# Attention: the product of probabilities with values as two half-width matmuls

### What does this kernel compute?

```python
# block 1
p = jax.nn.softmax(logits, -1).astype(v.dtype)
return jnp.einsum('bthk,btkd->bthd', p, v_sel)
...
# block 2, MLA
p = jax.nn.softmax(s, axis=-1)
return jnp.einsum('bhqk,bkhd->bqhd', p.astype(v.dtype), v)
...
# block 2, dilated, for each of three patterns
o = jnp.einsum('nbhqk,nbkhd->nbqhd', (p / den).astype(v.dtype), vb)
```

### What was edited?

The stationary operand is cut at 64 queries. The first half is multiplied into partitions 0 to 63 of the output bank, the second into partitions 64 to 127, for each key block in turn. The moving operand is the same for both. The 560 products become 1120 matmuls; nothing else changes.

```diff
                         for c, v in enumerate(vs):
-                            ins = pe.matmul(obank[t % 2][:, h * HD:(h + 1) * HD],
-                                            pT[:, m % 2, p * w + c * P:p * w + (c + 1) * P], v,
-                                            start=(c == 0), stop=(c == len(vs) - 1))
+                            for a in range(0, P, HD):
+                                at = p * w + c * P + a
+                                ins = pe.matmul(obank[t % 2][a:a + HD, h * HD:(h + 1) * HD], pT[:, m % 2, at:at + HD], v,
+                                                start=(c == 0), stop=(c == len(vs) - 1))
                     ins.then_inc(summed, 1)
```

### Where does the old version spend its time?

The page is one execution under the profiler, slowest core; times in us unless marked ns, Lnnn a source line. Parts: engine busy times, 40 slices in busy tenths (PEclk is TensorE's granted clock), DMA queues, the critical chain, the costliest instruction groups (busy, mean ns, idle before and its releaser), DMA issues. The chain is left out here.

```text
span 1503.8 us, 20161 instructions
## 1 busy us (share of the span) xinstructions
PE 1288.5 (86%) x7568; PEld 1030.9 (69%) x7568; DVE 703.1 (47%) x1271; ACT 462.1 (31%) x1011; POOL 421.1 (28%) x358
## 2 busy tenths in 40 slices
PE   7997789949999439899999999999888948999782
PEld 6776467839999329778989978788676844554440
DVE  5797773634343474763762636673124351111112
ACT  4542343223233144443242243433222311111110
POOL 5355211211010205312423324134323302332213
PEclk9999779959999769999999999999989968999996
DMA  7300350169996422301221303322113489999995
GB/s 265 112 0 1 129 208 31 42 245 379 373 387 249 131 88 77 113 1 32 87 71 71 112 30 112 115 64 77 56 58 115 184 356 364 418 419 419 419 385 184
DMA packets 65285, 262.33 MB, mean 174 GB/s; under 512 B 8456, under 2 KB 18312, under 8 KB 52384
## 3 DMA queue, kind: packets, MB, share of 16 engines
q1 hardware_dynamic: 54176, 233.73, 40.5%
q0 software_dynamic: 9216, 21.00, 4.0%
q10 hardware_dynamic: 1792, 6.29, 1.2%
HBM read 242.04 MB, written 29.43 MB: 181 GB/s over the span
## 5 line engine op out<-in xcount | busy, mean ns | idle before, releaser
L1703 POOL TENSOR_TENSOR block_w_lo<-block_w,block_w_hi 128x512 fp32r<-128x512 f32 x96 | 130.4, 1361 | 219.8 <-ACT block_w_hi L1681 219.8
L241 PE MATMUL dil_bank<-block_w_hi,xT_hi 128*128 128x512 f32 x288 | 116.8, 406 | 4.3 <-PEq L830 4.3
L2380 PE MATMUL e_gu<-e_w,e_xT 128*64 128x256 f32 x896 | 105.8, 390 | 15.3 <-DMA e_w<-in_gu 14.6
L1681 ACT ACTIVATE block_w_hi<-block_w 128x512 fp32r<-128x512 f32 x96 | 60.4, 631 | 182.9 <-PE dil_bank L243 117.5
L242 PE MATMUL dil_bank<-block_w_lo,xT_hi 128*128 128x512 f32 x288 | 115.0, 399 | 0.0
L243 PE MATMUL dil_bank<-block_w_hi,xT_lo 128*128 128x512 f32 x288 | 114.9, 399 | 0.0
L2380 PEld LDWEIGHTS e_gu<-e_w,e_xT 128*64 128x64 f32 x896 | 63.9, 140 | 48.9 <-DMA e_w<-in_gu 16.5
L241 PEld LDWEIGHTS dil_bank<-block_w_hi,xT_hi 128*128 128x128 f32 x288 | 77.6, 269 | 8.8 <-issue 4.7
L242 PEld LDWEIGHTS dil_bank<-block_w_lo,xT_hi 128*128 128x128 f32 x288 | 77.8, 270 | 4.0
L243 PEld LDWEIGHTS dil_bank<-block_w_hi,xT_lo 128*128 128x128 f32 x288 | 77.6, 269 | 4.3
L2442 DVE TENSOR_TENSOR e_prod<-e_sg,e_gu 128x128 f32<-128x128 f32 x32 | 9.2, 287 | 140.4 <-ACT e_sg L2473 140.4
(11 more groups left out here) (506 smaller groups left out, 3116.1 us busy)
## 6 DMA issues: line engine op xcount, KB each, us to landing
e_w<-in_gu SPq DMA_DIRECT2D x44, 2048.0 KB, 18.0
e_w<-in_dn SPq DMA_DIRECT2D x48, 1024.0 KB, 19.9
block_w<-in_w_dil SPq DMA_DIRECT2D x9, 2048.0 KB, 8.1
block_w<-in_w_out SPq DMA_DIRECT2D x4, 2048.0 KB, 9.0
block_w<-in_w_gates SPq DMA_DIRECT2D x4, 2048.0 KB, 9.0
w_t<-in_w_in_t SPq DMA_DIRECT2D x12, 512.0 KB, 3.5
slot_rows<-blank SPq DMA_DIRECT2D x12, 512.0 KB, 6.3
slot_rows<-e_y ACTq DMA_DIRECT2D x16, 384.0 KB, 8.9
```

Of the source, the lines that this page charges most:

```text
L241: pe.matmul(out, lhs[0], rhs[0], start=first, stop=False)
L1681: act.activation(wh[:, j % RING, 0:width[i]], k.w[:, slot, c, 0:width[i]], ACT.Copy).then_inc(hi_ready, 1)
L1703: pool.tensor_tensor(wl[:, j % RING, 0:width[i]], k.w[:, (q0 + i) % 2, c, 0:width[i]], wh[:, j % RING, 0:width[i]].bitcast(F32), ALU.subtr ...
L2380: ins = pe.matmul(gubank[t % 2][g * S:(g + 1) * S, 0:2 * FG], xT[t % 2][:, turned_at(c):turned_at(c) + S], w1_piece(slot.of[t], w, 2 * FG) ...
```

### How long did it take before?

| what | value |
|---|---|
| time, median of 3 | 1508.91 us (1508.77 to 1510.16) |
| span of the profiled execution | 1503.8 us |
| TensorE matmul (PE) busy | 1288.5 us, 86% |
| TensorE weight load (PEld) busy | 1030.9 us, 69% |
| VectorE (DVE) busy | 703.1 us, 47% |
| ScalarE (ACT) busy | 462.1 us, 31% |
| matmuls | 7568 |
| products at L894 | 160 in dsa, 160 in mlaatt, 240 in dilatt |

### Did it help?

The edit saved 0.67% of the run time.

| | before | after |
|---|---|---|
| time, median of 5 | 1508.91 us (1503.54 to 1511.78) | 1499.01 us (1498.39 to 1499.46) |
| ratio, 95% interval | | 0.9933 (0.9916 to 0.9950) |
| span of the profiled execution | 1503.8 us | 1496.9 us |
| matmul (PE) busy | 1288.5 us | 1280.5 us |
| weight load (PEld) busy | 1030.9 us | 1007.6 us |

The kernel is faster by 9.9 us, 0.7%. The forecast was 21 us.

A forecast was written before the change was run, and what follows sets the result against it. TensorE was taken to bound the attention stages, its products held by weight loads. Saving 0.035 to 0.055 us on each of 560 products gives 20 to 31 us, counted as 21 us: 1488 us predicted, range 1475 to 1511 us.

The forecast's parts named there:

- What bounds the attention stages: Three attention stages: TensorE bound, busy 43.04 of 44.00 us in the MLA stretch; products held by weight loads, about 0.11 us each.
- Two half loads side by side: Attention products: the two column halves load side by side, so a pair costs 0.055 to 0.075 us instead of 0.11.
- The prediction's aside: Attention products: if half loads follow one another, nothing changes; within 0.2% was given 0.11.
- The sum: Attention products: 20 to 31 us saved before discounts, of which 21 us was counted.
- gross term: Attention products: 0.035 to 0.055 us saved on each of 560, 20 to 31 us.
- The discounts: First stage, waiting for copies, gives perhaps half its share; each batch's last matmul keeps its latency; 21 us counted.
- The rival: Attention products: matmul with load has a floor, at 0.08 us a pair takes 0.16; about 1537 us; slower given 0.14.

### Why was the prediction half right?

**What bounds the attention stages: right.** TensorE was said to be the bound, with weight loads and not columns as its limit. After the change the pair of half-width matmuls that replaces one trace row of before (an f32 product of the program is two such rows) takes 0.059 us instead of 0.11 us, though each of the two halves takes all the moving columns. Nearly all that the attention stages gained came out at the end: 10.8 us in the trace, 9.9 us in the median. Waits for VectorE's copies grew only little in the dilated stage, from 0.5 us (2 times) to 2.0 us (9 times) ahead of the products.

**Two half loads side by side: right.** This was read from a stretch of the experts where four 64-column loads ended within 0.20 us. In the changed kernel the loads start in pairs, 0.059 us from pair to pair. With the same half-width products ordered so that neighbours use the same half, loads start singly at the same spacing for most of a batch, sixteen take 0.83 us instead of 0.55 us, and the kernel took 1511.72 us instead of 1499.01 us. The prediction's aside, that half loads one after another would change nothing, holds as well: two in a row on one half take 0.116 us, the whole load 0.11 us. The Trainium skill says in "TensorEngine Tiling (Array Packing)", Key Properties, that different tiles can load weights and multiply in parallel. The trace agrees, with its pairs.

**The sum: its gross term was right, a term was missing.** The prediction put 0.035 to 0.055 us for each of 560 trace rows and settled on 21 us. The bursts gave about 0.052 us a row, 29 us. The step that failed is the cost of going from one use of the array to the other, which the sum put at nothing without a reason. It is the main cause of the shortfall: **each change between whole-width and half-width use of the array costs about 0.17 us, since the first weight load after it is no longer pulled in under the matmuls before it.** The products come in 80 batches of 2 to 4, and each batch stands between turning matmuls on the whole array and either scores or more turning matmuls. On the way in, after the turning matmuls, the change is always new: in the trace after, TensorE sat idle 64 times, 11.2 us in all, ahead of a half-width product for nothing that any other engine did, and 11 times more it waited there for a copy. On the way out it is new for 41: 24 times scores on 96 rows follow, 17 times turning matmuls. Where scores on 64 rows follow (29 times), a change stood there before already. 105 x 0.17 = 18 us of the 29 us are lost by it, and 29 - 18 = 11 us is what was measured within about 1 us.

The runs show it three ways. With only the first product of each batch cut, the kernel took 1526.16 us, 17.5 us more than the 1508.64 us of the kernel before beside it, although the cut product itself is cheaper. With only the last product cut, and so the same matmuls, it took 1516.06 us: the dilated batch then takes 2.28 us instead of 2.47 us, since one change fell away. With the latent attention left whole the time was 1498.23 us, as good as with the full change: what its batches of 4 products gained by it (0.08 us each) its batches of 2 products lost (0.12 us each).

The Trainium skill has this as a rule in "TensorEngine Tiling (Array Packing)", Key Properties: "Changing tiling mode (not just tile) drains the TensorE". The trace agrees: before the change the products' first load began 0.27 us ahead of the end of the turning matmuls, after it 0.07 us. It puts the price of one change here at 0.15 to 0.17 us in weight loads.

**The discounts: about the right size, for the smaller cause.** The prediction took some microseconds off because the first stage waits for copies and each batch ends in a matmul's latency. The first stage gave 5.1 us (56.6 to 51.5 us from first to last product), of the 160 x 0.052 = 8.3 us that its rows could give. Its waits for copies ahead of the products did grow, from 16.3 to 18.1 us; its changes of shape, 14 gaps on the way in and 9 new ones on the way out, cost more, 23 x 0.17 = 3.9 us. How much of the 5.1 us is owed to the granted clock (0.79 before, 0.83 after) stays open: in another trace with the same code in this stage and a clock of 0.79 it took 1.3 us longer.

**The rival, a floor of about 0.08 us for each matmul: wrong here.** Half-width matmuls with 64 moving columns came in pairs 0.059 us apart, 0.03 us each. The slowness that could have appeared had another source, and it shows in the batches of 2 products of the latent attention, which got slower.

**The warning was in the trace before.** In the kernel before, the latent attention's score loads (96*128) started at 658.36 us, 0.08 us before the products' loads ended (658.44 us); the dilated attention's score loads (64*128) started at 988.52 us, 0.07 us after theirs had ended (988.45 us). The same place in the same order, with another array shape behind it, and the next load 0.15 us later: laid side by side, these price a change of shape before it is made.

```profile
657.47 0.97 PEld L894 LDWEIGHTS mlaatt_out<-mla_v,mlaatt_pT 128*128 128x128 f32 x8
658.36 0.30 PEld L863 LDWEIGHTS mlaatt_scores<-mla_kT,mla_qT 96*128 96x128 f32 x2
...
987.48 0.97 PEld L894 LDWEIGHTS dilatt_out<-dil_nat,dilatt_pT 128*128 128x128 f32 x8
988.52 0.30 PEld L863 LDWEIGHTS dilatt_scores<-dil_qkT 64*128 64x128 f32 x4
```

### What carries over to other kernels?

Before cutting a matmul into half-array pieces, count how often the stream changes between array shapes, and set 0.17 us per change against about 0.05 us per trace row of 128x64 f32 saved: by that estimate a batch pays from 4 rows on where one change is new, and only from 7 rows on where two are (of the latter, batches of 6 rows lost 0.02 us here and batches of 8 gained 0.08 us). Put half-width work next to work that is already in another shape, make its bursts long, and alternate the halves from one matmul to the next, as the order alone was worth 12.7 us.

### What did the runs show of the hardware that was not expected?

- A change of array shape (128*128 to 128*64, or back) held the next weight load back by 0.15 to 0.17 us, without any semaphore. Leaving 128*64 for 64*128 cost no more than leaving 128*128 for it: in the dilated attention the scores' load comes 0.07 us after the end of the products' loads in both kernels.
- Half-width f32 loads of 64 columns on the same half start 0.058 us apart; on alternating halves two start at once at that spacing; whole-width ones are 0.11 us apart. Narrower loads alone gain nothing.
- Ordered by halves, a batch of 8 loads was as fast as with the halves alternating (0.32 and 0.31 us); batches of 12 and 16 took 0.59 and 0.83 us instead of 0.43 and 0.55 us, with six of their loads starting in pairs.
- Scores on 96 rows of the array (96*128) behaved as whole-array work: before the change their loads went in under the products without a gap.
